# Final norm of a decoder trunk: token sums moved into the last projection, outputs scaled and stored in groups

### What does this kernel compute?

```python
def rmsnorm(x, g):
    xf = x.astype(jnp.float32)
    r = lax.rsqrt(jnp.mean(xf * xf, axis=-1, keepdims=True) + EPS)
    return (xf * r * g.astype(jnp.float32)).astype(x.dtype)

def swiglu_ffn(h, w_in, w_out):
    g, u = jnp.split(h @ w_in, [D_FF], axis=-1)
    return (jax.nn.silu(g) * u) @ w_out
...
    yp = yp + swiglu_ffn(rmsnorm(yp, norm_ffn[i]), w_ffn_in[i], w_ffn_out[i])
    ys = ys + swiglu_ffn(rmsnorm(ys, norm_ffn[i]), w_ffn_in[i], w_ffn_out[i])
y_prompt = rmsnorm(yp, norm_final)
y_sample = rmsnorm(ys, norm_final)
```

### What was edited?

Seven edits, all after the last whole tile of the projection. The sums of part 0 move into tile 6 of part 1 (ahead of its chunks 2 and 3 of six), the spread of part 0 into tile 7 (ahead of chunk 1), the sums over tile 6 of part 1 also into tile 7 (ahead of chunk 5). The second spread of part 0 is gone: ScalarE copies bank 6 into `rbc`, and both VectorE and GpSimd read that copy. ScalarE multiplies all 16 pieces of `x` by the gain, not three. VectorE then multiplies by the inverse norm alone, and several tiles at once: tiles 3, 4, 5 of part 0 singly, 6 and 7 together, part 1 in two groups of four. Each group is one transfer, six on this queue, not thirteen. VectorE makes the diagonal of part 0 before it adds tile 6 of part 1.

```diff
--- before.py
+++ after.py
@@ -231,6 +231,8 @@
 COLS = ([(c * P, P) for c in range(3)], [(0, P), (P, NS_TOK)])
 BY_POOL = (0, 1, 2)
 LAST_TILES = (KC - 2, KC - 1)
+Y_PARTS = ((0, slice(3, 4)), (0, slice(4, 5)), (0, slice(5, 6)), (0, slice(6, KC)), (1, slice(0, 4)), (1, slice(4, KC)))
+GAINED_EARLY, GAINED_PART0, GAINED_ALL = 2 * (KC - 2), 2 * (KC - 2) + 2, 2 * KC
 
 
 def tiles_in_order():
@@ -649,10 +651,10 @@
             for n in range(O_HALF + STAGE, NBLK):
                 stage_free(n - STAGE)
                 sp.dma_start(wst[:, n % STAGE, :], w[ORDER[n]]).then_inc(arrived[n % STAGE], 16)
-            for i, (a, m) in enumerate([(0, m) for m in range(3, KC)] + [(1, m) for m in range(KC)]):
+            for i, (a, m) in enumerate(Y_PARTS):
                 sp.wait_ge(y_done, i + 1)
                 sp.dma_start(io["y"][:, m, TOKENS[a]], x[:, m, TOKENS[a]]).then_inc(s_y, 16)
-            sp.wait_ge(s_y, 16 * 2 * KC)
+            sp.wait_ge(s_y, 16 * (len(Y_PARTS) + len(BY_POOL)))
 
 
         @block.gpsimd
@@ -1115,12 +1117,12 @@
                     ins = mm(ps[:, bank, t0:t0 + m], mean1[0:m, :], diags[a][0:m, c, 0:m], start=True, stop=True)
                 ins.then_inc(rb_done, 1)
 
-            def last_sums(a):
-
-                for i, src in enumerate((gs, sq)):
-                    pe.wait_ge(sq_last, 2 * a + i + 1)
-                    ins = token_sums(a, src, (False, True)[i])
-                ins.then_inc(tok_sums, 1)
+            def last_sums(a, i):
+
+                pe.wait_ge(sq_last, 2 * a + i + 1)
+                ins = token_sums(a, (gs, sq)[i], (False, True)[i])
+                if i:
+                    ins.then_inc(tok_sums, 1)
 
             def last_down():
 
@@ -1133,21 +1135,22 @@
                             pe.wait_ge(*split_of(n))
                             pe.wait_ge(*added(1, m - 2))
                         for c in range(f1 - f0):
+                            if a == 1 and i == 0 and c in (2, 3):
+                                last_sums(0, c - 2)
+                            if a == 1 and i == 1 and c == 1:
+                                spread(0, 6)
+                            if a == 1 and i == 1 and c == 5:
+                                last_sums(1, 0)
                             hi, lo = hidden_tile(f0 + c)
                             w = slice(c * P, (c + 1) * P)
                             ins = three(ps[:, 2 * i + a, 0:n_tok], (whi[:, n % RING, w], wlo[:, n % RING, w]),
                                         (hi[:, s], lo[:, s]), c == 0, c == f1 - f0 - 1)
                         ins.then_inc(last_half, 1)
-                        if a == 1 and i == 0:
-                            last_sums(0)
                     if a == 0:
                         pe.wait_ge(acc_done, KC * 5 - 2)
                         for half in range(2):
                             token_sums(half, acc, None)
-                spread(0, 6)
-                last_sums(1)
-                pe.wait_ge(last_read, 2)
-                spread(0, 2)
+                last_sums(1, 1)
                 spread(1, 7)
 
             ffn(0)
@@ -2171,24 +2174,26 @@
 
             def scaled(a, m):
                 s = TOKENS[a]
-                stt(x[:, m, s], x[:, m, s], gains[:, 4, m:m + 1], ps[:, 6 + a, 0:s.stop - s.start], ALU.mult, ALU.mult
-                    ).then_inc(y_done, 1)
+                n_tok = s.stop - s.start
+                dve.wait_ge(x_gained, GAINED_ALL if a else (GAINED_EARLY if m.stop <= KC - 2 else GAINED_PART0))
+                inverse = ps[:, 7, 0:n_tok] if a else rbc[:, s]
+                tt(x[:, m, s], x[:, m, s], inverse.unsqueeze(1).to_broadcast([P, m.stop - m.start, n_tok]), ALU.mult
+                   ).then_inc(y_done, 1)
 
             dve.wait_ge(acc_done, KC * 5 - 2)
             last_tile(0, 0)
             last_tile(0, 1)
+            diagonal(0)
             last_tile(1, 0)
-            diagonal(0)
+            dve.wait_ge(rb_copied, 1)
+            for part in Y_PARTS[0:3]:
+                scaled(*part)
             last_tile(1, 1)
-            dve.wait_ge(rb_done, 1)
-            scaled(0, 3)
-            scaled(0, 4)
+            scaled(*Y_PARTS[3])
             diagonal(1)
-            for m in range(5, KC):
-                scaled(0, m)
-            dve.wait_ge(rb_done, 3)
-            for m in range(KC):
-                scaled(1, m)
+            dve.wait_ge(rb_done, 2)
+            for part in Y_PARTS[4:]:
+                scaled(*part)
 
 
         @block.scalar
@@ -2627,16 +2632,27 @@
             ffn(1)
 
 
-            act.wait_ge(sq_done, KC * 4 + len(BY_POOL))
-            for m in BY_POOL:
-                fn(x[:, m, TOKENS[0]], x[:, m, TOKENS[0]], ACT.Copy, scale=gains[:, 4, m:m + 1]).then_inc(x_gained, 1)
+            def gained(a, m):
+                fn(x[:, m, TOKENS[a]], x[:, m, TOKENS[a]], ACT.Copy, scale=gains[:, 4, m:m + 1]).then_inc(x_gained, 1)
+
+            act.wait_ge(sq_done, KC * 5 - 2)
+            for a in range(2):
+                for m in range(KC - 2):
+                    gained(a, m)
+            for i, m in enumerate(LAST_TILES):
+                act.wait_ge(sq_last, i + 1)
+                gained(0, m)
             act.wait_ge(tok_sums, 1)
             fn(scol[:, 0:3], ps[:, 4, 0:6:2], ACT.Sqrt, bias=epsc[:, :]).then_inc(tok_std, 1)
+            act.wait_ge(sq_last, 3)
+            gained(1, KC - 2)
+            act.wait_ge(rb_done, 1)
+            fn(rbc[:, TOKENS[0]], ps[:, 6, TOKENS[0]], ACT.Copy).then_inc(rb_copied, 1)
+            act.wait_ge(sq_last, 4)
+            gained(1, KC - 1)
             act.wait_ge(tok_sums, 2)
             fn(scol[:, 4:5], ps[:, 5, 0:1], ACT.Sqrt, bias=epsc[:, :])
             fn(scol[0:NS_TOK, 5:6], ps[0:NS_TOK, 5, 2:3], ACT.Sqrt, bias=epsc[0:NS_TOK, :]).then_inc(tok_std, 1)
-            act.wait_ge(rb_done, 2)
-            fn(rbc[:, TOKENS[0]], ps[:, 2, TOKENS[0]], ACT.Copy).then_inc(rb_copied, 1)
             for i, m in enumerate(BY_POOL):
                 act.wait_ge(y_pool, i + 1)
                 act.dma_start(io["y"][:, m, TOKENS[0]], x[:, m, TOKENS[0]]).then_inc(s_y, 16)
```

### What does the profiler show before the change?

The page is one execution under the profiler, slowest core; times in us unless marked ns, Lnnn a source line. Parts: engine busy times, 40 slices in busy tenths (PEclk is TensorE's granted clock), DMA queues, the critical chain, the costliest instruction groups (busy, mean ns, idle before and its releaser), DMA issues.

```text
span 1240.5 us, 23995 instructions
## 1 busy us (share of the span) xinstructions
PE 1227.0 (99%) x9252; PEld 1184.1 (95%) x9252; DVE 927.8 (75%) x1713; ACT 673.7 (54%) x1285; POOL 375.5 (30%) x262
## 2 busy tenths in 40 slices
PE   9999999999999999999999999999999999999997
PEld 9988899999999999999889998899999999999997
DVE  5666757999777876668556888678998777876755
ACT  6465644477577766743022454224477677766632
POOL 1000033422222222236565444365422222222210
PEclk9999999999999999999999999999999999999999
DMA  9411112267777777733232332223177777777722
GB/s 339 170 36 52 50 54 85 69 143 166 175 161 167 162 170 161 171 109 121 78 110 90 120 111 101 91 84 106 66 167 168 161 169 161 168 166 165 162 97 77
DMA packets 58930, 160.69 MB, mean 130 GB/s; under 512 B 8017, under 2 KB 12049, under 8 KB 57377
## 3 DMA queue, kind: packets, MB, share of 16 engines
q1 hardware_dynamic: 33536, 106.87, 27.7%
q0 software_dynamic: 21312, 38.81, 19.3%
q10 hardware_dynamic: 3968, 13.49, 2.9%
HBM read 151.66 MB, written 9.44 MB: 130 GB/s over the span
## 4 chain that ended last, share of the span: by engine, by line
PE 93%; DVE 4%; issue 2%; ACT 1%; DVEq 0%; ACTq 0%
PE ps L721 28%; PE ps L723 27%; PE ps L722 27%; PE ps L865 1%; PE ps L912 1%; PE ps L888 1%; PE ps L1213 1%; PE ps L1220 1%; PE ps L839 1%; PE ps L1204 0%; DVE more_sum L1670 0%; PE ps L1240 0%; PE ps L806 0%; PE ps L1228 0%; PE ps L755 0%
## 5 line engine op out<-in xcount | busy, mean ns | idle before, releaser
L672 POOL TENSOR_TENSOR wlo<-wst,whi 128x1024 fp32r<-128x1024 f32 x63 | 160.6, 2549 | 240.7 <-ACT whi L2330 238.0
L721 PE MATMUL ps<-xhi,whi 128*128 128x288 f32 x688 | 209.0, 304 | 0.5 <-DVE gs L1575 0.5
L722 PE MATMUL ps<-xlo,whi 128*128 128x288 f32 x688 | 202.9, 295 | 0.0
L723 PE MATMUL ps<-xhi,wlo 128*128 128x288 f32 x688 | 202.2, 294 | 0.0
L681 POOL DMA_DIRECT2D wlo<-w_blocks_in x100 | 86.7, 867 | 288.5 <-ACT wlo L2411 284.6
L721 PEld LDWEIGHTS ps<-xhi,whi 128*128 128x128 f32 x688 | 129.0, 187 | 8.7 <-issue 8.5
L721 PE MATMUL ps<-thi,more_hi 128*128 128x288 f32 x432 | 128.0, 296 | 1.8 <-ACT kept L2429 1.7
L722 PEld LDWEIGHTS ps<-xlo,whi 128*128 128x128 f32 x688 | 129.3, 188 | 0.2
L723 PEld LDWEIGHTS ps<-xhi,wlo 128*128 128x128 f32 x688 | 129.5, 188 | 0.0
L723 PE MATMUL ps<-bhi,wlo 128*128 128x288 f32 x432 | 127.9, 296 | 0.0
L721 PE MATMUL ps<-bhi,whi 128*128 128x288 f32 x432 | 127.9, 296 | 0.0
(11 more groups left out here) (364 smaller groups left out, 3766.9 us busy)
## 6 DMA issues: line engine op xcount, KB each, us to landing
wst<-w_blocks_in SPq DMA_DIRECT2D x187, 512.0 KB, 3.7
wlo<-w_blocks_in POOLq DMA_DIRECT2D x100, 256.0 KB, 4.5
more_lo<-w_blocks_in POOLq DMA_DIRECT2D x48, 256.0 KB, 5.6
S<-s_in ACTq DMA_DIRECT2D x4, 1024.0 KB, 5.0
s_sample_out<-S ACTq DMA_DIRECT2D x4, 1024.0 KB, 4.7
x<-x_in SPq DMA_DIRECT2D x8, 288.0 KB, 7.2
bias<-bias_in SPq DMA_DIRECT2D x1, 2048.0 KB, 12.2
ktx<-ktx_in SPq DMA_DIRECT2D x1, 1024.0 KB, 14.5
```

Source lines behind the costliest of these rows:

```text
L672: nc.gpsimd.tensor_tensor(lo, wst[:, slot, :], raw(hi), ALU.subtract).then_inc(w_split, 1)
L721: mm(out, stat[0], mov[0], start=start, stop=False, skip_group_check=skip)
L722: mm(out, stat[0], mov[1], start=False, stop=False, skip_group_check=skip)
L723: return mm(out, stat[1], mov[0], start=False, stop=stop, skip_group_check=skip)
```

### What were the times without the change?

| | |
|---|---|
| median of 3 runs | 1241.98 us (1241.83 to 1244.2) |
| profiled execution | 1242.38 us, its span 1240.5 us |
| TensorE (PE) busy | 1227.0 us, 99% |
| VectorE (DVE) busy | 927.8 us, 75% |
| ScalarE (ACT) busy | 673.7 us, 54% |
| GpSimd (POOL) busy | 375.5 us, 30% |
| mean granted TensorE clock | 0.998 |

### Faster or slower?

New time over old: 1.0016, so close to no change.

The changed kernel is slower: 1243.8 us median (1242.58 to 1245.98) against 1241.83 us (21 runs of each), a ratio of 1.0016 with a 95% interval of 1.001 to 1.0022. The profiled execution took 1243.45 us with a span of 1241.6 us; that of before took 1242.38 us with a span of 1240.5 us, so the two traces show 1.1 us of the 2.0 us between the medians. The trace of the changed kernel comes into the stretch 0.4 us earlier (the tiles of part 0 end at 1222.37, not 1222.77).

What follows compares the result with a forecast made beforehand. TensorE was taken to bound almost everything, the last 20 us passing to VectorE, then the output stores. Earlier stores were to save 0.9 to 1.2 us of 1242, giving 1240.9 us, range 1239.2 to 1242.3.

Steps and rivals of the forecast that it cites:

- The sums of part 0 would be ready 1.2 us sooner, ScalarE's table load just in time: Inside tile 6 of part 1: sums end near 1226.0, not 1227.20; ScalarE's gain copies and 1.28 us load done about then.
- The last tile of part 1 would end about 1.1 us later for the work put inside it: Tile 7: it now holds tile 6's sums (about 0.4 us) and part 0's spread (at most 0.85), so ends later.
- The second root would come 1.1 us later: Square root for part 1, after tile 7: at 1232.0 against 1230.87 before.
- 2.03 us from the second root to the end of the second spread, as before: Part 1, after its square root: unchanged length, so part 1 is scaled from 1234.1.
- Two grouped operations of about 1.0 us for part 1: VectorE's scaling of part 1: two of 768 columns instead of eight of 0.325 us, ending near 1236.1 (1236.17 before).
- The stores would set the end, 5.8 us without a gap from 1233.1: Output stores: three part 0 tiles leave before 1233, 1.77 MB remain from about 1233.1, done at 1238.9; the gain's source.
- The way named for slower, to 1244.7 us, held-back groups that drain at 200 GB/s together with a late table load: Kernel's end: last two groups take 3.9 us from 1236.9, load shifts the chain 1.28 us; slower by over 0.2%: 0.06.

### Why was the prediction wrong?

The forecast was a gain, to 1240.9 us; measured was a loss, 1243.8 against 1241.83 us. That the kernel stayed within 0.2% of the one before, to which 0.72 was given, is luck: the path by which it was to stay there is not the one that it took.

The main cause is contention between VectorE and GpSimd over SBUF, for which the forecast had no term. The change had VectorE multiply three tiles by the inverse norm from its SBUF copy, at the moment at which GpSimd multiplies three others by the same copy. They took turns: VectorE needed 3.10 us for the three and GpSimd 3.91. With VectorE reading the inverse norm from PSUM instead, all else alike, they needed 1.48 and 2.91 us, and the kernel went from 1243.8 back to 1241.72 us (ratio to the kernel before 0.9997, 0.9988 to 1.0006). About 0.9 us of that came by way of TensorE, which then stood idle for less time ahead of its last sums and its last spread and made them in 0.59 and 0.85 us, not 0.90 and 1.41. With GpSimd held back until VectorE had scaled part 0, the same SBUF operands took VectorE 1.50 us; the kernel took 1242.53 us (ratio 1.0007, 0.9998 to 1.0016), as GpSimd then held up the making of the second diagonal matrix (1.62 us, not 0.44). So it is the two engines together, and not the operands. The Trainium skill, in "SBUF — State Buffer", section "Who interferes with whom", says that a VectorE instruction with two SBUF inputs contends with a GpSimd instruction that reads SBUF; these traces agree, with 3.10 us against 1.48 and 1.50. Which part of SBUF the two engines share is not shown by a run.

Point by point:

- **The sums of part 0 would be ready 1.2 us sooner, ScalarE's table load just in time: right in the main.** The root behind them began at 1225.84, against 1227.24 before; as the trace ran 0.4 us early, that is 1.0 us sooner. The table load ended at 1225.51. The copy of the inverse norm ended at 1228.55, forecast near 1228.9.
- **The last tile of part 1 would end about 1.1 us later for the work put inside it: right,** measured 1.28 us from the end of part 0's tiles.
- **The second root would come 1.1 us later: wrong, the step that failed.** It was worked out as if VectorE would add the last tile as soon as TensorE had it. In VectorE's order three multiplications of part 0 now stand ahead of that add. The forecast put the wait for them at nothing, which holds at 0.5 us each, their time without GpSimd; they took 3.10 us together, and the add came 1.43 us after the tile (0.04 before). The square behind it took 0.77 us, not 0.36, again beside GpSimd. With 0.4 us for the earlier start, the root was 3.3 us later, not 1.1.
- **2.03 us from the second root to the end of the second spread, as before: wrong, 2.59 us.** TensorE, idle for 2.6 us while VectorE was held up, had its granted clock go from 1.0 to 0.5 (2.4 to 1.2 GHz); the sums ahead of the root took 0.90 us, not 0.59, and the spread 1.41, not 0.85. With TensorE kept busy by matmuls that nobody reads its clock stayed at 1.0, they took 0.59 and 0.85 us, and the kernel 1243.11 us (ratio 1.0008, 0.9999 to 1.0017), 0.7 us less than the changed kernel; the intervals of the two overlap.
- **Two grouped operations of about 1.0 us for part 1: right,** 1.82 us together.
- **The stores would set the end, 5.8 us without a gap from 1233.1: wrong.** Tiles 6 and 7 of part 0, forecast for 1232.3, were scaled only by 1233.6. The transfers ran dry from 1237.4 to 1238.2 because the groups of part 1 were scaled only by 1237.3 and 1238.2. The end was set by the chain from the sums of part 1 to their scaling, and what the store queue had gained did not count.
- **The way named for slower, to 1244.7 us, held-back groups that drain at 200 GB/s together with a late table load: did not happen,** so that its time lies near the measured one by chance. The groups moved at 301 to 340 GB/s. With part 1 scaled and stored tile by tile the kernel took 1244.19 us (ratio 1.0019, 1.001 to 1.0028), no better.

Where the hoped-for gain went: with VectorE reading the inverse norm of part 0 from PSUM, the kernel is level with the one before, and its trace (span 1240.2 us against 1240.5) shows why. From the end of part 0's tiles the last tile ended 1.3 us later than before, for the work put inside it, and from its add to the sums passed 1.58 us and not 0.90, for the square, which also has two SBUF operands, took 1.13 us beside GpSimd (0.36 us with GpSimd idle). Against that stood 1.4 us less from the second spread to VectorE's end and 0.9 us less from there to the end of the span. Whether the kernel would beat the one before if the square too were kept from GpSimd was not tried.

### What carries over to other kernels?

When operands move from PSUM to SBUF, look at what GpSimd does in the same microseconds: here one operand's place decided between 1.48 and 3.10 us, and the cost fell on a later tile that stood behind in program order. Here, moving GpSimd in time only moved the meeting: held back, it met VectorE's making of the second diagonal matrix, which took 1.62 us, not 0.44. Work put beside a full engine must be priced with the neighbour it will then have, and the chain behind it with the clock that TensorE has after the wait.

### What did the runs show of the hardware?

While both multiplied from SBUF, the ends of their operations alternated: VectorE's second and third ended 0.4 us after GpSimd's first and second, GpSimd's second and third about 0.9 us after VectorE's second and third. Alone, or with one operand of VectorE in PSUM, one took about 0.5 us on VectorE and 0.97 on GpSimd, so the traces fit turns of whole operations better than a slower run side by side. The multiplication of a matrix by a column of scalars (`tensor_scalar`), with one full SBUF operand, was held up as well: 1.62 us for the two diagonal pieces beside GpSimd, 0.44 us without. The Trainium skill, in "SBUF — State Buffer", section "Who interferes with whom", counts `tensor_scalar` among the operations that can take the pair of ports shared with GpSimd; the 1.62 us agree with that.

The fall of TensorE's clock did not come at the same moment of each trace: after the same 2.6 us of idle time the sums took 0.90 us in the changed kernel's trace (granted clock 0.5) and 0.59 us in that of the kernel that scales and stores part 1 tile by tile (clock 1.0), where only the spread was slow (1.41 us, clock 0.5).

Stores of 96 KB each at the end moved at 175 to 244 GB/s, the same tiles in transfers of 384 KB at 301 to 340 GB/s.
